# A two-layer hybrid mixer trunk: norm weight row unscaled and asked for ahead of x, first roots in two halves, bias turned later, second layer's cast ending at 4.7 periods

## The chip, the cores and the metric

The kernel runs on the 8 cores of one Trainium2 chip, each core on two of the sixteen sequences, with no exchange among the cores. The metric is the time on the device in microseconds, of the slowest core.

## The reference

Two layers over x (16, 2048, 1024), float32, with sixteen learned meta tokens in front of each sequence. One layer:

```python
h = rms_norm(x, g_pre)                  # x * rsqrt(mean(x*x) + 1e-6) * g_pre
proj = h @ w_in                         # 1024 -> 8448
ya = window_attention(q, k, v, sinks, rel_bias) * silu(ag)   # window 128, 8 heads on 2
yr = retention(rq, rk, rv) * silu(rg)   # 4 heads of 128, chunkwise recurrent, group norm
yc = (cb * conv3(cc * cx)) * silu(cg)   # depthwise, width 3
mixed = sum_g sigmoid(merge_g) * (y_g @ w_branch_g)
x = x + rms_norm(mixed @ w_out, g_post)
```

The attention adds a bias that depends on the distance only (32 buckets, 8 heads) to its scores. The output is the real tokens of the last layer.

## The kernel before

**Chunks and periods.** A core works through 16 chunks of 512 tokens (4 blocks of 128): 4 chunks of a sequence, 2 sequences, 2 layers. The sixteen meta tokens are a small chunk of their own in each layer, worked beside its first chunk; names with an m at the end (`hTm`, `qrTm`) are theirs. The work is software-pipelined: in one period the projections of chunk i run interleaved with the merge (merge gates `m`, branch projections `br`, output projection `o`) of chunk i-1. `period_units` lists a period's groups of matmuls. A `br` group counts half a position and all others one, so the first period has 42 positions (no merge yet), each later one with both parts 86, 1376 in all.

**The order by hand.** `make_order` gives each operation of each engine a position: that of the group of matmuls that it belongs to, plus a lag from the tables `LAG`, `S_AT`, `KV_AT` and others (`FIRST` for the first period). The sorted list is walked by every engine's program, and each engine takes its own kinds from it, in this order. So an instruction that waits holds back all that stands behind it on its engine. Slots for PSUM banks (8), x buffers (5) and others are dealt out along the same list (class `Slots`); a slot is waited for by a semaphore on its last reader.

**Normalization.** `norm(c, p, lead, q, step)` places, for a chunk: the x loads (`xl`, SyncE, L1911), the sum of squares of each block (`nsq`, ScalarE, L1185), nine small DVE instructions (`nrs`, L1377 then the steps of a Newton inverse root, L1334 to L1343) on the sums of all four blocks together, the multiplication by root and weight row (`nmul`, DVE, L1391), and the turn (`nT`, TensorE, L955, with `hTe` on ScalarE, L1195; from the sixth chunk on by a DMA transpose, `hD`). In the first period ScalarE's squares of the second chunk stand at positions 17.94 to 20.94, between the tanh (`gtA`, L1244) of the gate tiles. The sums are not divided by 1024; instead `gps` (DVE, L1366) multiplies the weight row `gpre` by 32 once per layer, and `nmul` waits for it. The row is loaded by `gpl` (SyncE, L1890), spread over 128 partitions; in the first layer the order of SyncE's queue is meta tokens, four x blocks, `gpre`, `cf`, `rotm`, `wcv`, `rot`, then the bias scratch (`Gscr`, L1883, and its reading back skewed into `mx`, L1886, which waits for the scratch).

```python
BG = (1.4, 5.0)
put(-46.2, "gpl", metas[0])
norm(metas[0], -50, 1.0, -40, 0.0)
norm(cur, -46.3, 1.0, -10, 1.5)
put(-46, "gps", metas[0])
```

**Weights.** The first chunk's tiles come as float32 from `w_packed` and are cast by POOL's queue (L1761) into a ring of 40 KB; SyncE stores each one as bf16 to HBM (`ws`, L1948), from where later chunks of the layer load it (L1938). The first nine fit the ring at once, and POOL's program starts them when the last x block of the first chunk is there; each further one waits for the last use and for the store of the tile in its place. The second layer's weights are cast from HBM to HBM on POOL's queue (`bg`, L1769), 38 transfers with positions spread by their offset over 1.4 to 5.0 periods (times 86). The last tile is `o1`.

**Bias.** Four matmuls with a flipped identity (`bT`, L945) turn `mx` into the bias tables, ScalarE copies them (`bTe`), and the softmax step (`sm`, DVE, L1531) waits for the last copy. `FIRST['bias']` is the position of the first, the others follow by 0.6. `FIRST['meta']` is the place of the meta tokens' scores behind the last q projection.

**Transposes.** From the sixth chunk on (`TURN` is 5) probabilities, keys, outputs and x are turned by DMA transposes on SyncE's queue (L1871); before it TensorE turns them. The keys' transposes (`kD`) stand at 17.7 to 25.2 of a period, the product that uses them (`kv`, L1092) from 31.1 on, the next chunk's x loads at 32.2. The merge of chunk 0 begins with the second period (L1151); its output projection is L1164.

Of the kernel before, what the change touches and what calls it, by code (L numbers as in the profile page):

```python
# [18 lines left out]
RMS_EPS = 1e-6  # L19
# [211 lines left out]
def norm_group(c, b, nreal):  # L231
# [5 lines left out]
BG = (1.4, 5.0)  # L237
# [8 lines left out]
         'meta': 13.0,  # L246
         'bld': -41.9,
         'bias': 9.0}
# [18 lines left out]
def spread(a, b, first=0.0, last=1.0):  # L267

    n = len(a)
    at = [(i, 0, j) for j, i in enumerate(range(n))]  # L270
    at += [(n * (first + (last - first) * (j + 0.5) / len(b)), 1, j) for j in range(len(b))]
    return [(a if w == 0 else b)[j] for _, w, j in sorted(at)]

# [25 lines left out]
def make_order(metas, reals):  # L299
# [6 lines left out]
    def put(pos, kind, c, a=None):  # L306
        jobs.append((pos, len(jobs), kind, c, a))

    def norm(c, p, lead, q, step):
# [4 lines left out]
        for k in range(RSQRT + 1):  # L314
            put(q - LAG["nrs"] + k * LAG["rstep"], "nrs", c, k)
# [72 lines left out]
    for i in range(len(reals) + 1):  # L388
# [5 lines left out]
        if cur is not None:  # L394
            lead = [metas[cur.l]] if cur.s == 0 and cur.k == 0 else []
            if i == 0:
                for b in range(2):
                    put(-99 + b, ("vset", "row")[b], None)
                put(-46.2, "gpl", metas[0])
                norm(metas[0], -50, 1.0, -40, 0.0)  # L400
                norm(cur, -46.3, 1.0, -10, 1.5)
                put(-46, "gps", metas[0])
# [105 lines left out]
        if i + 1 < len(reals):  # L508
# [3 lines left out]
            if new.s == 0 and new.k == 0:  # L512
                put(q - LAG["xl"] - 2.0, "gpl", metas[new.l])
                put(q - 7, "gps", metas[new.l])
                norm(metas[new.l], q - LAG["xl"] - .1, 5.0, q - 4, 0.0)
# [61 lines left out]
def build_program(nseq=2, nblk=16, depth=2):  # L577
# [132 lines left out]
    with es:  # L710
# [617 lines left out]
        def vector_program(e):  # L1328
# [34 lines left out]
            for kind, c, a in order:  # L1363
                if kind == "gps":
                    v.wait_ge(d_gp, 16 * (c.l + 1))
                    e.tensor_scalar(out=gpre[:], in0=gpre[:], scalar1=32.0, scalar2=None, op0=ALU.mult  # L1366
                                    ).then_inc(done["gps"], 1)
                elif kind == "gqs":
# [3 lines left out]
                elif kind == "nrs":  # L1372
                    r, nb = c.T, c.nb
                    st = nst[n_of.of[("nsq", c.i, 0, 0)][0]]
                    if a == 0:
                        v.wait_ge(*at("nsq", c, nb - 1))
                        ins = e.tensor_scalar(out=st[0:r, 4:4 + nb], in0=st[0:r, 0:nb], scalar1=1024.0 * RMS_EPS,  # L1377
                                              scalar2=None, op0=ALU.add)
                    else:
                        v.wait_ge(*at("nrs", c, a - 1))  # L1380
                        ins = rsqrt_step(a - 1, st[0:r, 8:8 + nb], st[0:r, 4:4 + nb], st[0:r, 12:12 + nb])
                    ins.then_inc(done["nrs"], 1)
                elif kind == "nmul":
# [4 lines left out]
                    v.wait_ge(*at("nrs", c, RSQRT))  # L1388
                    v.wait_ge(*at("gps", metas[c.l]))
# [354 lines left out]
        def pool_program(e):  # L1744
# [3 lines left out]
            for kind, c, a in order:  # L1748
                if kind == "w":
# [4 lines left out]
                    pl.wait_ge(*x_here("xl", reals[0], NB - 1))  # L1754
# [276 lines left out]
```

## Time and profile before

| | us |
|---|---|
| median of the runs shown | 2719.25 |
| the profiled execution | 2714.66 |
| its span on the slowest core | 2713.0 |
| TensorE (PE) busy in it | 2629.0 (97%) |
| VectorE (DVE) busy | 1893.9 (70%) |
| ScalarE (ACT) busy | 965.8 (36%) |
| GpSimd (POOL) busy | 700.5 (26%) |

The profile is of one execution, on the slowest of its cores, unless another core is named. Its times run from the first instruction of that core. In a row of the timeline the bracket holds how long the engine had stood idle before the instruction and what ended it. PE is TensorE's matmuls, SPq is SyncE's queue; an instruction that issues a DMA has the time of its issue, not of the transfer. PEclk is the granted clock of TensorE as a share of the full one (2.4 GHz; 0.5 is 1.2 GHz). x blocks are counted from 0 to 3.

### The profile page before, as it was taken

What the parts mean: (1) busy time and instruction counts of PE and PEld (TensorE: products, weight loads), DVE (VectorE), ACT (ScalarE), POOL (GpSimd) and SP (SyncE); (2) the same over time, 40 slices, a digit from 0 to 9 for tenths busy, and PEclk for the clock granted to TensorE, in tenths of its full rate; (3) what the DMA queues carried; (4) which work ended last, traced back from release to release, by engine and by line L of the source; (5) the groups of instructions that cost most, each with busy time, mean ns of one, the idle gap of its engine ahead of it and who ended that gap; (6) DMA issues with size and microseconds to landing.
All of it is one profiled execution on the core that took longest, in us unless ns stands there. A gap on an engine that the chain in (4) does not pass through costs nothing.

```text
span 2713.0 us, 54096 instructions; the slowest of 8 cores (2693.9 to 2713.0 us)
## 1 busy us (share of the span) xinstructions
PE 2629.0 (97%) x15496; PEld 1264.1 (47%) x15496; DVE 1893.9 (70%) x5206; ACT 965.8 (36%) x2059; POOL 700.5 (26%) x666
## 2 busy tenths in 40 slices
PE   5899999999999899999999999999999999999997
PEld 2455545445454444444444444444444444444443
DVE  4767858577585685957769585785857678585775
ACT  2444435243342333323343242333324233342322
POOL 1014133231333213233121322322233231323300
PEclk9899999999999999999999999999999999999999
DMA  9979878879799977768758686887858787686673
GB/s 197 222 191 236 250 176 215 245 194 233 199 218 242 223 229 203 205 207 216 214 185 214 198 235 205 230 236 202 199 190 231 217 216 232 200 192 217 184 218 120
DMA packets 345383, 572.12 MB, mean 211 GB/s; under 512 B 220992, under 2 KB 222024, under 8 KB 338568
## 3 DMA queue, kind: packets, MB, share of 16 engines
q1 hardware_dynamic: 327720, 523.51, 65.8%
q0 software_dynamic: 17376, 45.16, 11.7%
q8 instruction: 134, 2.20, 0.3%
q14 instruction: 153, 1.25, 0.2%
HBM read 507.10 MB, written 78.71 MB: 216 GB/s over the span
## 4 chain that ended last, share of the span: by engine, by line
PE 87%; DVE 5%; DMA 5%; issue 2%; POOL 0%; SPq 0%; DVEq 0%; ACT 0%; ACTq 0%; POOLq 0%
PE ps L974 58%; PE ps L1151 10%; PE ps L1164 8%; PE ps L1001 4%; DMA x<-x 2%; PE ps L1020 1%; PE ps L1052 1%; DVE f L1679 1%; DMA wr<-w_packed 1%; PE ps L988 1%; PE ps L1036 1%; DMA kt<-krT 1%; DVE h L1391 1%; DMA k<-k 1%; DVE f L1410 1%
## 5 line engine op out<-in xcount | busy, mean ns | idle before, releaser
L974 PE MATMUL ps<-hT,wr 128*128 128x512 bf16 x7808 | 1776.4, 381 | 13.1 <-DVE f L1679 10.4
L974 PEld LDWEIGHTS ps<-hT,wr 128*128 128x128 bf16 x7808 | 745.5, 98 | 879.4 <-issue 38.6
L1257 ACT ACTIVATE k<-ps 128x512 bf16<-128x512 f32 x384 | 228.4, 595 | 676.2 <-PE ps L974 670.1
L1679 DVE SCALAR_TENSOR_TENSOR f<-k,ps 128x512 f32<-128x512 bf16 x384 | 255.2, 684 | 173.5 <-PE ps L1151 170.5
L1531 DVE CUSTOM_DVE_ANT_0 f<-ps,bias,nsink 128x256 f32<-128x256 f32 (+2 forms) x520 | 214.6, 468 | 130.2 <-PE ps L1020 126.9
L1846 POOL TENSOR_TENSOR f<-f 128x512 f32<-128x512 f32 (+1 forms) x128 | 154.8, 1210 | 510.9 <-DVE f L1679 510.8
L1829 POOL TENSOR_SCALAR f<-u,wcv 128x512 f32<-128x512 bf16 x56 | 87.5, 1562 | 675.5 <-DVE u L1466 673.9
L1269 ACT ACTIVATE p<-f,ast 128x256 bf16<-128x256 f32 (+2 forms) x520 | 216.4, 488 | 96.9 <-DVE ast L1531 96.7
L1164 PE MATMUL ps<-wr,mx 128*128 128x512 bf16 x1024 | 228.9, 379 | 1.6 <-DVE mx L1699 1.6
L1244 ACT ACTIVATE f<-ps 128x512 f32<-128x512 f32 (+1 forms) x204 | 114.6, 570 | 209.9 <-PE ps L974 209.7
L1858 POOL TENSOR_TENSOR mx<-f 128x512 bf16<-128x512 f32 x120 | 161.4, 1345 | 66.5 <-DVE f L1679 57.8
L1501 DVE SCALAR_TENSOR_TENSOR f<-u,wcv,f 128x512 f32<-128x512 bf16 x64 | 79.9, 1249 | 109.3 <-POOL f L1829 109.2
L1164 PEld LDWEIGHTS ps<-wr,mx 128*128 128x128 bf16 x1024 | 99.1, 98 | 119.5 <-issue 2.9
L1151 PE MATMUL ps<-sag,wr 128*128 128x512 bf16 x512 | 133.2, 383 | 0.0
L1151 PE MATMUL ps<-cga,wr 128*128 128x512 bf16 x512 | 133.1, 383 | 0.0
L1818 POOL TENSOR_TENSOR qrT<-f 128x512 bf16<-128x512 f32 x60 | 76.4, 1274 | 215.5 <-DVE f L1410 215.5
L1151 PE MATMUL ps<-srg,wr 128*128 128x512 bf16 x512 | 131.5, 379 | 0.0
L1408 DVE TENSOR_TENSOR f<-ps,rot 128x512 f32<-128x512 f32 x128 | 88.1, 688 | 61.8 <-PE ps L974 59.8
L1323 ACT ACTIVATE junk<-ps 128x512 bf16<-128x512 f32 (+1 forms) x130 | 77.6, 597 | 149.9 <-PE ps L1164 149.9
L1251 ACT CAST k<-ps 128x512 bf16<-128x512 f32 (+1 forms) x72 | 38.9, 540 | 257.3 <-PE ps L974 257.3
L1001 PE MATMUL ps<-wr,hT 128*128 128x512 bf16 x512 | 120.7, 379 | 0.0
L1818 POOL TENSOR_TENSOR krT<-f 128x512 bf16<-128x512 f32 x60 | 76.0, 1267 | 145.8 <-DVE f L1410 145.8
(178 smaller groups left out, 2759.1 us busy)
## 6 DMA issues: line engine op xcount, KB each, us to landing
wr<-w_bf SPq DMA_DIRECT2D x285, 512.0 KB, 5.8
wr<-w_bf SPq DMA_DIRECT2D x120, 768.0 KB, 6.0
wr<-w_bf SPq DMA_DIRECT2D x45, 1024.0 KB, 6.5
wr<-w_bf SPq DMA_DIRECT2D x120, 384.0 KB, 5.4
x<-x SPq DMA_DIRECT2D x64, 512.0 KB, 7.9
x<-xs SPq DMA_DIRECT2D x64, 512.0 KB, 6.6
xs<-x SPq DMA_DIRECT2D x32, 512.0 KB, 8.3
out<-x SPq DMA_DIRECT2D x32, 512.0 KB, 6.5
```

Source lines behind the costliest of these rows:

```text
L974: ins = e.matmul(ps[slot[0]][:, 0:c.W], lhsT=w[:, k, col:col + 128], rhs=x[:, k, 0:c.W], start=(k == 0), stop=(k == 7))
L1001: ins = e.matmul(ps[slot[0]][0:r, :], lhsT=x[:, k, a * 128:a * 128 + r], rhs=w[:, k, :], start=(k == 0), stop=(k == 7))
L1151: ins = e.matmul(ps[slot[0]][:, 0:c.W], lhsT=w[:, 4 * g + k, :], rhs=x[:, k, 0:c.W], start=(k == 0), stop=(k == 3))
L1164: ins = e.matmul(ps[slot[0]][0:r, :], lhsT=x[:, k, b * 128:b * 128 + r], rhs=w[:, k, :], start=(k == 0), stop=(k == 7))
L1244: e.activation(out=fb[f[0]][:, 0:c.W], in_=ps[slot[0]][:, 0:c.W], func=AF.Tanh, scale=0.5).then_inc(done["gtA"], 1)
L1257: e.activation(out=k[:, 0:c.W], in_=ps[slot[0]][:, 0:c.W], func=AF.Tanh, scale=0.5).then_inc(done["tme"], 1)
L1269: ins = e.activation(out=pp[p[0]][0:r, j, 0:nk], in_=sf[j // 2][0:r, j % 2, 0:nk], func=AF.Exp, scale=-1.0, bias=st[0:r, 20 + j:21 + j])
L1531: ins = e.tensor_tensor_reduce(out=sf[hh][0:r, cc, 0:nk], in0=sc[hh][0:r, cc * 256:cc * 256 + nk], in1=bias[0:r, h, b0:b0 + nk], scale=-1. ...
L1679: e.scalar_tensor_tensor(out=fb[f[0]][:, 0:n], in0=k[:, 0:n], scalar=1.0, in1=ps[slot[0]][:, 0:n], op0=ALU.add, op1=ALU.mult).then_inc(don ...
L1818: e.tensor_tensor(out=buf(c, "krT" if nm == "rk" else "qrT")[:, h, 0:n], in0=A[:, 0:n], in1=B[:, 0:n], op=ALU.add).then_inc(done["rtB"], 1)
L1846: e.tensor_tensor(out=A[:, 0:n], in0=A[:, 0:n], in1=B[:, 0:n], op=ALU.add).then_inc(done["ms1"], 1)
L1858: e.tensor_tensor(out=(mxm if c.meta else mx)[:, a, 0:n], in0=A[:, 0:n], in1=B[:, 0:n], op=ALU.add).then_inc(done["ms2"], 1)
```

## The change

The factor 32 on the weight row goes (`gps`, one DVE instruction per layer): the first root step now divides the sums by 1024, with a second operation in the same instruction, and `nmul` waits for the row's load itself. The first layer's row is asked for ahead of the x blocks of the first chunk. The roots of the first chunk are made in two groups of two blocks, the second at 4.75 positions behind the first. POOL's first weight loads wait for x block 2 instead of 3. The bias is turned at 14.5 instead of 9.0, the meta tokens' scores in the first period stand 11.5 instead of 13.0 behind. At the second layer the meta tokens' roots, multiplication and turn stand 1.8 positions later. The second layer's cast is spread over 1.4 to 4.7 periods.

```diff
--- before.py
+++ after.py
@@ -234,7 +234,7 @@
     return b if b % 2 == 0 or alone else b - 1
 
 
-BG = (1.4, 5.0)
+BG = (1.4, 4.7)
 RSQRT = 8
 S_AT = [-0.58, 3.65, 6.51, 12.54, 17.84, 23.61, 33.74, 39.04]
 KV_AT = [1.18, 6.25, 24.69, 25.17]
@@ -243,9 +243,10 @@
 FIRST = {'S': [15.76, 18.29, 20.99, 23.5, 26.0, 31.0, 35.16, 35.65],
          'kv': [4.01, 8.93, 13.0, 15.5],
          'rS': [1.77, 4.67, 9.09, 10.49],
-         'meta': 13.0,
+         'meta': 11.5,
          'bld': -41.9,
-         'bias': 9.0}
+         'bias': 14.5,
+         'half': 4.75}
 
 
 def tile_of(nm, t):
@@ -272,6 +273,13 @@
     return [(a if w == 0 else b)[j] for _, w, j in sorted(at)]
 
 
+def root_groups(c):
+
+    if c.meta:
+        return [[0]]
+    return [[0, 1], [2, 3]] if c.r == 0 else [list(range(NB))]
+
+
 def period_units(cur, old):
 
 
@@ -311,8 +319,10 @@
         for b in range(c.nb):
             put(p + b * 0.01, "xl", c, b)
             put(p + lead + b, "nsq", c, b)
-        for k in range(RSQRT + 1):
-            put(q - LAG["nrs"] + k * LAG["rstep"], "nrs", c, k)
+        for bs in root_groups(c):
+            w = q - LAG["nrs"] + FIRST["half"] * (bs[0] > 0)
+            for k in range(RSQRT + 1):
+                put(w + k * LAG["rstep"], "nrs", c, (bs[0], k))
         for b in range(c.nb):
             put(q + b * step - LAG["nmul"], "nmul", c, b)
             if turn_of("nT", c, b) == "hD":
@@ -396,10 +406,9 @@
             if i == 0:
                 for b in range(2):
                     put(-99 + b, ("vset", "row")[b], None)
-                put(-46.2, "gpl", metas[0])
+                put(-46.4, "gpl", metas[0])
                 norm(metas[0], -50, 1.0, -40, 0.0)
                 norm(cur, -46.3, 1.0, -10, 1.5)
-                put(-46, "gps", metas[0])
                 put(-44, "once", None)
                 put(-43, "rtl", cur)
                 put(-42, "Lst", None)
@@ -511,8 +520,7 @@
             q = at[("m", (7, G_ORDER[2]))] + LAG["nT"] if old is not None else starts[-1] - 12.0
             if new.s == 0 and new.k == 0:
                 put(q - LAG["xl"] - 2.0, "gpl", metas[new.l])
-                put(q - 7, "gps", metas[new.l])
-                norm(metas[new.l], q - LAG["xl"] - .1, 5.0, q - 4, 0.0)
+                norm(metas[new.l], q - LAG["xl"] - .1, 5.0, q - 2.2, 0.0)
             norm(new, q - LAG["xl"], LAG["nsq"], q, LAG["nstep"])
     return jobs, tiles, uses, starts
 
@@ -1361,32 +1369,31 @@
             ins.then_inc(done["row"], 1)
 
             for kind, c, a in order:
-                if kind == "gps":
-                    v.wait_ge(d_gp, 16 * (c.l + 1))
-                    e.tensor_scalar(out=gpre[:], in0=gpre[:], scalar1=32.0, scalar2=None, op0=ALU.mult
-                                    ).then_inc(done["gps"], 1)
-                elif kind == "gqs":
+                if kind == "gqs":
                     v.wait_ge(d_gq, 16 * (c.l + 1))
                     e.tensor_scalar(out=gpost[:], in0=gpost[:], scalar1=32.0, scalar2=None, op0=ALU.mult
                                     ).then_inc(done["gqs"], 1)
                 elif kind == "nrs":
-                    r, nb = c.T, c.nb
+                    r = c.T
+                    b, k = a
+                    n = max(len(bs) for bs in root_groups(c) if bs[0] == b)
                     st = nst[n_of.of[("nsq", c.i, 0, 0)][0]]
-                    if a == 0:
-                        v.wait_ge(*at("nsq", c, nb - 1))
-                        ins = e.tensor_scalar(out=st[0:r, 4:4 + nb], in0=st[0:r, 0:nb], scalar1=1024.0 * RMS_EPS,
-                                              scalar2=None, op0=ALU.add)
-                    else:
-                        v.wait_ge(*at("nrs", c, a - 1))
-                        ins = rsqrt_step(a - 1, st[0:r, 8:8 + nb], st[0:r, 4:4 + nb], st[0:r, 12:12 + nb])
+                    if k == 0:
+                        v.wait_ge(*at("nsq", c, b + n - 1))
+                        ins = e.tensor_scalar(out=st[0:r, 4 + b:4 + b + n], in0=st[0:r, b:b + n],
+                                              scalar1=1024.0 * RMS_EPS, scalar2=1.0 / 1024.0, op0=ALU.add, op1=ALU.mult)
+                    else:
+                        v.wait_ge(*at("nrs", c, (b, k - 1)))
+                        ins = rsqrt_step(k - 1, st[0:r, 8 + b:8 + b + n], st[0:r, 4 + b:4 + b + n],
+                                         st[0:r, 12 + b:12 + b + n])
                     ins.then_inc(done["nrs"], 1)
                 elif kind == "nmul":
                     r = c.T
                     x = xb[x_of.of[("xl", c.i, a, 0)][0]]
                     st = nst[n_of.of[("nsq", c.i, 0, 0)][0]]
                     hh = h_of.of[(kind, c.i, a, 0)]
-                    v.wait_ge(*at("nrs", c, RSQRT))
-                    v.wait_ge(*at("gps", metas[c.l]))
+                    v.wait_ge(*at("nrs", c, (max(bs[0] for bs in root_groups(c) if bs[0] <= a), RSQRT)))
+                    v.wait_ge(d_gp, 16 * (c.l + 1))
                     v.wait_ge(*gone(hh))
                     e.scalar_tensor_tensor(out=hb[hh[0]][0:r, :], in0=x[0:r, :], scalar=st[0:r, 8 + a:9 + a],
                                            in1=gpre[0:r, :], op0=ALU.mult, op1=ALU.mult).then_inc(done["nmul"], 1)
@@ -1751,7 +1758,7 @@
                     if not (l == 0 and r_ == 0):
                         continue
                     kc, n, off = plan[nm]
-                    pl.wait_ge(*x_here("xl", reals[0], NB - 1))
+                    pl.wait_ge(*x_here("xl", reals[0], NB - 2))
                     for x in w_free[a]:
                         lk, lc, la = last_use[(tiles[x][1], tiles[x][2])]
                         pl.wait_ge(*at(lk, lc, la))
```

## Rows read from the trace of the kernel before

**Rows 1.** The page: span, and the chain that ended last by engine.
```profile
span 2713.0 us, 54096 instructions; the slowest of 8 cores (2693.9 to 2713.0 us)
...
PE 87%; DVE 5%; DMA 5%; issue 2%; POOL 0%; SPq 0%; DVEq 0%; ACT 0%; ACTq 0%; POOLq 0%
```
**Rows 2.** The view of the cores: span and mean granted clock of two of eight.
```profile
core 3: 2713.0 us, clock 0.991
core 4: 2703.0 us, clock 0.993
```
**Rows 3.** Waits of TensorE, whole span of core 3: us in total, times, longest.
```profile
PE ps L955 <- DVE h L1391: 30.5, 7, 22.0
...
PE ps L1092 <- DMA kt<-krT: 7.9, 3, 7.2
PE ps L1102 <- DVE qrTm L1419: 4.7, 1, 4.7
PE ps L945 <- DMA mx<-Gscr: 3.8, 1, 3.8
```
**Rows 4.** Timeline of core 3, 0 to 34 us: start, duration, engine, line, tiles.
```profile
12.93 1.06 ACT L1185 ACTIVATE junk<-x 128x1024 bf16<-128x1024 f32 x1 [1.41 <-DMA x<-x]
...
16.39 4.86 POOL L1761 DMA_DIRECT2D wr<-w_packed  x9 [13.52 <-DMA x<-x]
...
17.23 0.74 DVE L1366 TENSOR_SCALAR gpre<-gpre 128x1024 f32<-128x1024 f32 x1 [8.84 <-DMA gpre<-norm_pre]
...
21.83 0.15 DVE L1377 TENSOR_SCALAR nst<-nst 128x4 f32<-128x4 f32 x1
...
23.72 0.33 SPq L1948 DMA_DIRECT2D w_bf<-wr  x1
...
24.25 5.03 DVE L1391 SCALAR_TENSOR_TENSOR h<-x,nst,gpre 128x1024 bf16<-128x1024 f32 x4
...
31.69 3.57 PE L974 MATMUL ps<-hT,wr 128*128 128x512 bf16 x8 [1.05 <-ACT hT L1195]
```
**Rows 5.** Chain of waits of core 3, 0 to 130 us: its longest piece.
```profile
54.73 42.74 DMA x<-x
```
**Rows 6.** Busy us by stretch, core 3: PE, PEld, DVE, ACT, POOL; PEclk, DMA share, GB/s.
```profile
60.00:100.00 40.00, 32.37 (x251) 15.96 (x248) 27.14 (x86) 13.00 (x34) 3.16 (x6) 0.91 1.03 215
```
**Rows 7.** Timeline of ScalarE, 76 to 112 us: core 3, then core 5.
```profile
97.60 1.06 ACT L1185 ACTIVATE junk<-x 128x1024 bf16<-128x1024 f32 x1 [4.09 <-DMA x<-x]
...
94.02 1.06 ACT L1185 ACTIVATE junk<-x 128x1024 bf16<-128x1024 f32 x1 [2.74 <-DMA x<-x]
```
**Rows 8.** Line 1151 on TensorE, first and last start: core 3, then core 5.
```profile
L1151 PE MATMUL ps<-cgam,wr x32: 169/169/173, 184.6 to 275.8; 128*128 128x16 bf16 x32
...
L1151 PE MATMUL ps<-cgam,wr x32: 169/169/173, 178.7 to 269.9; 128*128 128x16 bf16 x32
```
**Rows 9.** Timeline of core 3, 870 to 930 us.
```profile
880.27 1.18 SPq L1871 DMA_TRANSPOSE kt<-krT  x1
...
895.12 1.20 SPq L1871 DMA_TRANSPOSE kt<-krT  x1
...
895.82 0.64 POOL L1769 DMA_DIRECT2D w_bf<-w_packed  x1
...
908.45 0.59 PE L1092 MATMUL ps<-Vr,kt 128*128 128x128 bf16 x4 [7.21 <-DMA kt<-krT]
```
**Rows 10.** Busy time by stretch, core 3, columns as in rows 6.
```profile
1245.00:1270.00 25.00, 20.77 (x115) 9.33 (x114) 22.57 (x51) 6.78 (x15) 10.90 (x8) 0.93 0.46 131
1260.00:1265.00 5.00, 4.53 (x23) 1.95 (x24) 4.18 (x13) 0.27 (x1) 0.81 (x1) 0.66 0.01 3
...
910.00:920.00 10.00, 10.00 (x44) 4.17 (x43) 5.20 (x15) 2.90 (x7) 2.53 (x2) 0.88 0.94 284
```
**Rows 11.** Timeline of core 3, 1236 to 1275 us.
```profile
1257.33 0.69 DVE L1366 TENSOR_SCALAR gpre<-gpre 128x1024 f32<-128x1024 f32 x1
...
1260.47 0.35 PE L955 MATMUL ps<-ident,h 16*128 16x16 bf16 x8 [4.23 <-DVE h L1391]
```

## The prediction, made before the changed kernel was run

> **What bounds the kernel now.** I read the page first: the chain that ended last is 87% TensorE [rows 1], so only places where TensorE stands still, or runs at half speed after standing still, can give time back. The view of the cores says which core counts: the slowest is core 3 with 2713.0 us, then core 4 with 2703.0 is near [rows 2]. The waits of TensorE on core 3 name what this change can reach [rows 3]: 30.5 us for the normalized x (22.0 of it the start of the program), 7.9 us for a transposed key block, 4.7 us for the meta tokens' rotated queries, 3.8 us for the bias in `mx`. The timeline then places them: the start [rows 4], the middle at 908 us [rows 9], the turn of the layers at 1260 us [rows 11].
>
> **The start: what moves.** Before, DVE's in-order program puts the scaling of `gpre` (L1366) ahead of every root. Its row lands last, so DVE idles 8.84 us and scales at 17.23; the nine root steps of the first chunk run from 21.83 to 24.25 (2.4 us, 0.27 each) and the four multiplications take 5.03, to 29.28; the first real matmul is at 31.69, 2.4 behind [rows 4]. After, the row is asked for ahead of the four x blocks. The row (spread over 128 partitions) and the four blocks are 512 KB each on one queue, so I let them swap landing slots: block 2 now lands where block 3 did (the fourth of the five, about 16), block 3 where the row did, about 17.2, block 1 where block 2 did, about 12.9. DVE then has: scaling gone; meta roots and multiplication done by 12.5; roots of blocks 0 and 1 from 14.1 (12.93 plus its square of 1.2) to 16.5; multiplication 0 to 17.8; then the first root step of blocks 2 and 3, which waits for the square of block 3 at 18.4; by the positions (-11.24, -11.1, -11.04) multiplication 1 stands between this step and the other eight: 18.7, 19.9, 22.0; multiplications 2 and 3 end at 24.5. Against 29.28 that is 4.8 us sooner, and the first real matmul comes at 26.9. In two halves the roots issue nine instructions more (2.4 us), in DVE's idle time before block 3 lands; without that cover they would cost 2.4.
>
> The weight loads on POOL now wait for block 2 instead of block 3, and block 2 lands in block 3's old slot: their start stays at about 16.4, less at most 1.3. The first weight tile had landed when its store was issued at 23.72 [rows 4]; it is needed at about 25.4, so 1.7 us of cover is left, and if it lands later it takes that much of the 4.8.
>
> **The bias.** Its four matmuls move from position 9.0 to 14.5, 5.5 positions later (a position is about 1.95 us: 2713 us over the 1376 of the order). The 3.8 us wait for `mx` [rows 3] goes, TensorE being about 9 us short of it at the new place. What is late next there is DVE: three rotation multiplications and an addition of 0.69 us each per tile against 1.9 us of matmul. Of the two gains, 4.8 and 3.8, up to 8.6 us reach the ag projections; nothing is doubled.
>
> **Where this gain goes.** I take it at 0.5 us of 8.6, and this is the main choice of the forecast. ScalarE's order has the four squares of the second chunk's x blocks at positions 17.9 to 20.9, between the tanh of the gate tiles; ScalarE stands at each until its block has landed. On core 3 the chain of waits goes through one piece, the last of these blocks: 42.74 us from its issue at 54.73 [rows 5]. The DMA engines are full from 60 to 100 us (share 1.03) [rows 6]: in order come the nine weight loads beside the bias, then the stores of those weights, then x. Nothing in that order waits for TensorE's progress, and the weight loads start no sooner. So the last block still lands at 97.60, and ScalarE, nine microseconds early, stands nine microseconds longer. The argument is across the cores: the square starts at 97.60 on core 3 and 94.02 on core 5 [rows 7], the first matmul of the merge is at 184.6 and 178.7 [rows 8]: 87.0 and 84.7 behind. The same two rows on all eight cores give 84.7 to 87.0, while the start of the first real matmul differs by 2.8 us among them. The end of the first period hangs on this landing. Ends: -8.6 if it doesn't bind, and on the other side +6, if the block lands later (rival C). The 0.5 is the meta tokens' exponentials and transposes (11.5 for 13.0), of which one group leaves the crowded stretch behind the landing.
>
> The Trainium skill has a rule against the earlier start of the weights ("DMA: Bandwidth & Descriptors", Queues, rings and completion order): each DMA engine takes turns, a packet at a time, among the queues that have work. By it the first chunk's last x block would share with the weights. By the row, the slots above, POOL's issue is 1.2 us ahead of the last x block's landing, so it would cost at most 1.2 us of a gain that is lost anyway; the sum stays.
>
> **The cast of the second layer.** The casts lie at 1.4 periods plus a share by offset. The last one (1 MB written, offset 95.35%) was at position 415.6, 29.6 into the sixth period; now it is 391.0, 5.0 into it. POOL issued it at 895.82, 0.7 behind the fourth key transpose at 895.12; the transpose landed only as TensorE went on at 908.45, after 7.21 us [rows 9]. The clock fell to 0.88 over the next 10 us, 1.2 lost, and with the 1.5 us before 910 half lost, 2.0 in all [rows 10]. The transposes through DMA begin with the sixth period (TURN is 5), and every other cast near a key transpose falls before it, where TensorE turns; so the new places of the others (rv at 31.8 of the fourth, m7 at 28.3 of the fifth) hit none. The last cast goes 24.6 positions or some 47 us earlier, about 849; at some 16 us it is through before the first key transpose at 880.27 [rows 9]. Ends: -9.2 and 0 (the x loads that follow, or another cause). I take -9.2 on core 3; on the other seven the same wait is 0.0 to 5.2 us, so they gain less and the slowest core may change.
>
> **The turn of the layers.** TensorE waits 4.23 us for the meta tokens' x; just before, DVE had scaled `gpre` for 0.69 [rows 11]. The clock then was 0.66 over 5 us, 1.7 lost [rows 10]. Now the scaling is gone, and roots, multiplication and turn stand 1.8 positions later, behind three branch groups and one m group of TensorE (some 4.6 us) which cover the wait. Upper end: 4.2 + 1.7 = 5.9. But DVE is busy 22.57 of the 25 us around it [rows 10], and the branch results keep their banks until DVE has multiplied them. It can be at most 0.7 plus the 2.4 idle us ahead: 3.1. Lower end: 0.7. I take 3.1, the busy row being the nearest.
>
> **The sum.** Core 3: 2713.0 - 0.5 - 9.2 - 3.1 = 2700.2; core 4, without the transpose's wait, 2703.0 - 0.5 - 3.1 = 2699.4. The slowest core gives 2700, 12.8 less. The profiled execution took 2714.66 with 1.7 around the span, and is 4.6 below the median of the runs shown, 2719.25; so the same 12.8 off the median: **2706.5 us**.
>
> **The rivals.**
> A, the forecast, 0.61.
> B, the start's gain stays (the last x block doesn't bind, or is drawn forward with the rest): 8.1 more, 2698. For it: the waits attribute only some 2.6 us to that place on core 3. Against: the eight distances above. Chance 0.14. The Trainium skill would have it so ("Perfetto Trace Analysis", Optimization Strategies): relieve the engine that the matmul engine waits for, here DVE, and matmul goes on; by that the sum is this rival's.
> D, the cast isn't what held the transpose (the four x loads are asked for in the same stretch), so it doesn't do what it is moved for: 9.2 less of gain, 2715.5. For it: two cores have the cast in the same place and hardly a wait. Chance 0.16.
> C, slower: the weights asked for early hold back SP's ring. Place: the last x block of the second chunk. On core 3 it lands 81.2 us behind the first weight issue (97.60 less 16.39). Each us more pushes the merge by one; if it lands 13 us later, past 110.6, the gain is eaten, and at 16 the time is 2722. Against: the ring holds the same bytes when the weights start. Chance 0.05.
> The rest, 0.04, is scatter of the slowest core.
>
> **Numbers.** Range 2695 to 2720: it takes in B and D and most of the scatter; the forecast alone would be 2701 to 2711. A measurement of this kernel tells about 2% from no change, 54 us: no case goes so far. Same 0.98, faster 0.01, slower 0.01.
>
> **What would show it.** Right: scaling gone, first real matmul at 26 to 28 us on core 3, no wait on `mx`; ScalarE's idle before the four squares grown by about 8 us and the last square still near 97 us; the merge 85 to 87 behind it; no wait over 2 us for a key transpose near 905; the 4.2 us wait at the turn under 2, with some waits for DVE behind it. Wrong: the last square well before 93 us and the merge with it (B), a key transpose that still waits in the sixth period (D), or the square after 105 (C).

## The result, and the profile after

Over all runs compared, the changed kernel stands at 0.997 of the kernel before (95% interval 0.9958 to 0.9982): some 8.2 us of 2718.9, where 12.8 were forecast. Its median is 2709.17 us against the 2706.5 predicted. The profiled execution took 2712.99 us.

The page and the view of the cores, of the changed kernel:

```profile
span 2711.3 us, 54106 instructions; the slowest of 8 cores (2695.8 to 2711.3 us)
...
PE 83%; DVE 6%; DMA 6%; issue 2%; SPq 2%; POOL 0%; DVEq 0%; ACT 0%; ACTq 0%; POOLq 0%
```
```profile
core 3: 2698.1 us, clock 0.992
core 4: 2696.6 us, clock 0.992
...
core 7: 2711.3 us, clock 0.994
```

Core 3 is 14.9 us shorter than in [rows 2], core 4 6.4 shorter, and core 7 (2697.7 before) is now the slowest. So the slowest core did change, and one core's gain is not the kernel's. The waits of TensorE on core 3:

```profile
PE ps L963 <- DVE h L1398: 21.8, 6, 12.5
PE ps L1060 <- DVE sag L1583: 8.1, 1, 8.1
PE ps L982 <- DVE f L1733: 4.3, 1, 4.3
```

Against [rows 3] the 22.0 of the start became 12.5, and the waits for `kt`, `qrTm` and `mx` have left the head of the list. Two lines are new, and no step of the prediction has them. The start, core 3 (answers to [rows 4]):

```profile
12.27 1.06 ACT L1193 ACTIVATE junk<-x 128x1024 bf16<-128x1024 f32 x1 [4.25 <-DMA x<-x]
...
15.12 0.17 DVE L1383 TENSOR_SCALAR nst<-nst 128x2 f32<-128x2 f32 x1 [2.81 <-ACT junk L1193]
...
16.28 4.75 POOL L1768 DMA_DIRECT2D wr<-w_packed  x9 [13.42 <-DMA x<-x]
...
22.30 2.48 DVE L1398 SCALAR_TENSOR_TENSOR h<-x,nst,gpre 128x1024 bf16<-128x1024 f32 x2 [0.18 <-DVE nst L1351]
...
27.19 3.57 PE L982 MATMUL ps<-hT,wr 128*128 128x512 bf16 x8 [1.05 <-ACT hT L1203]
```

DVE ends its four multiplications at 24.8 instead of 29.3, and real work begins 4.5 us sooner on this core, 3.7 on the mean of the eight (30.8 before, 27.1 after). Then ScalarE's last square of the second chunk, and the first matmul of the merge, core 3 (answer to [rows 7, 8]):

```profile
94.38 1.06 ACT L1193 ACTIVATE junk<-x 128x1024 bf16<-128x1024 f32 x1 [3.54 <-DMA x<-x]
```
```profile
L1159 PE MATMUL ps<-cgam,wr x32: 169/169/173, 178.0 to 269.2; 128*128 128x16 bf16 x32
```

The merge is 83.6 us behind that square. Over eight cores the first merge is at 180.4 us before and 179.6 after. The lead can be followed along TensorE's matmuls for the meta tokens (`hTm,wr`), as means of the eight cores: the sixteenth group starts at 88.1 us before and 79.2 after, 9.0 ahead; the eighteenth at 93.0 and 92.4. In between stand ScalarE's squares. Together ScalarE stood 4.7 us per core at the four of them before, and 11.7 after, 7.1 more.

The fifth period, 700 to 870 us, is where the new waits stand. TensorE, SP's queue, POOL and DVE of core 3, changed kernel:

```profile
802.46 0.60 PE L1060 MATMUL ps<-Vx,pT 128*128 128x65 bf16 x8 [8.10 <-DVE sag L1583]
830.75 9.43 PE L982 MATMUL ps<-hT,wr 128*128 128x512 bf16 x36 [4.31 <-DVE f L1733]
```
```profile
786.71 15.77 SPq L1878 DMA_TRANSPOSE hT<-h  x1
806.19 13.67 SPq L1878 DMA_TRANSPOSE hT<-h  x1
819.96 0.82 SPq L1918 DMA_DIRECT2D x<-x  x1
```
```profile
777.91 0.56 POOL L1776 DMA_DIRECT2D w_bf<-w_packed  x1
781.18 1.60 POOL L1776 DMA_DIRECT2D w_bf<-w_packed  x3
792.48 0.53 POOL L1776 DMA_DIRECT2D w_bf<-w_packed  x1 [9.70 <-DMA w_bf<-w_packed]
803.87 0.62 POOL L1776 DMA_DIRECT2D w_bf<-w_packed  x1 [10.86 <-issue]
```
```profile
800.69 1.29 DVE L1398 SCALAR_TENSOR_TENSOR h<-x,nst,gpre 128x1024 bf16<-128x1024 f32 x1 [10.13 <-DMA hT<-h]
829.25 0.75 DVE L1746 SCALAR_TENSOR_TENSOR x<-f,zst,x 128x512 f32<-128x512 f32 x1 [8.66 <-DMA x<-x]
```

Read from the bottom up. DVE's multiplication for the sixth chunk waits for a buffer `h` that a transpose through DMA still reads; behind it in DVE's order is the multiplication that TensorE's attention needs, so TensorE waits 8.10. The transposes hold SP's queue for 15.77 and 13.67 us. The x loads behind them are asked for late, DVE waits 8.66 for one, and TensorE 4.31. POOL had asked for six casts from 778 to 804. In the kernel before, POOL asked for four at once and for no other until 836, and the same two transposes were shorter:

```profile
787.31 2.12 POOL L1769 DMA_DIRECT2D w_bf<-w_packed  x4
```
```profile
792.40 4.97 SPq L1871 DMA_TRANSPOSE hT<-h  x1
801.38 7.57 SPq L1871 DMA_TRANSPOSE hT<-h  x1
```

Two measures serve the experiments. **Milestones**: the first start of the merge's line on TensorE in each period, mean of eight cores of one profile; their differences are period lengths. **Mean of cores**: the mean span of the eight cores, over the runs compared. The metric is the slowest core, which stands 5 to 11 us above it. Runs in which the cores of a die show a lower clock than the others are left out, which leaves three for a50_square_later, four for a50_x_early and six to nineteen for each of the others.

| kernel | ratio to before (95%) | mean of cores | mean slowest | first merge | 4th to 5th | 5th to 6th | 7th to 8th |
|---|---|---|---|---|---|---|---|
| before | 1 | 2702.4 | 2713.8 | 180.4 | 167.7 | 163.4 | 165.3 |
| changed | 0.9970 (0.9958-0.9982) | 2700.9 | 2708.7 | 179.6 | 179.4 | 157.9 | 161.7 |
| a_cast50 | 0.9979 (0.9965-0.9993) | 2697.5 | 2707.4 | 177.4 | 169.0 | 162.7 | 162.2 |
| b_cast47 | 0.9993 (0.9981-1.0005) | 2705.3 | 2711.8 | 179.5 | 177.7 | 159.5 | 165.1 |
| a50_square_later | 0.9936 (0.9912-0.9960) | 2687.1 | 2696.5 | 170.7 | 169.3 | 164.4 | 162.3 |
| a50_x_early | 0.9945 (0.9922-0.9968) | 2688.8 | 2699.8 | 168.5 | 169.9 | 162.9 | 161.8 |
| b_square_later | 0.9981 (0.9965-0.9996) | 2699.2 | 2708.6 | 176.2 | 170.4 | 163.7 | 165.1 |
| a50_square_bias9 | 0.9987 (0.9972-1.0002) | 2698.6 | 2708.2 | 178.3 | 172.4 | 163.3 | 162.4 |
| a50_turn_back | 0.9988 (0.9965-1.0010) | 2699.8 | 2709.7 | 177.8 | 167.3 | 162.6 | 163.3 |
| a47_square_later | 0.9960 (0.9939-0.9982) | 2693.2 | 2700.0 | 170.7 | 176.0 | 158.5 | 161.8 |
| a_tail_square_later | 0.9943 (0.9924-0.9962) | 2689.4 | 2697.2 | 170.5 | 177.7 | 159.5 | 162.4 |
| a47_square_gated | 0.9962 (0.9948-0.9976) | 2693.1 | 2702.3 | 171.1 | 177.0 | 160.6 | 161.7 |
| a_tail_gated | 0.9969 (0.9953-0.9984) | 2697.2 | 2703.3 | 170.1 | 167.4 | 173.4 | 162.0 |
| a_tail_gated_x | 0.9953 (0.9937-0.9969) | 2694.2 | 2699.4 | 166.8 | 168.2 | 175.4 | 161.8 |

The kernel before was run again beside each of three sets of experiments and gave a mean of cores of 2702.4, 2702.3 and 2701.4. The row of the changed kernel comes from a fourth set, for which the kernel before has times but no spans of cores; its times there were 2.8 to 4.7 us longer than in the other three. So the changed kernel's mean of cores, 2700.9, may be that much too high beside the other rows, and its ratio is the safer figure. Kernels with the same code up to there differ by up to 2.2 us at the first merge. Differences below 2 us in the first merge or the mean of cores are not read. The stretch from the seventh to the eighth merge is steadier: 161.7 to 162.4 in all kernels with the whole change at the turn, 165.1 to 165.3 in those without.

### The profile page after: what moved, and what is told of

It is laid out like the page before. It is cut to its first block, busy times and chain, and to the rows that moved or that the text cites. A ratio compares the mean times of both kernels' runs of the same rounds, so it can differ in the third digit from the quotient of the medians.

```text
span 2711.3 us, 54106 instructions; the slowest of 8 cores (2695.8 to 2711.3 us)
## 1 busy us (share of the span) xinstructions
PE 2625.0 (97%) x15496; PEld 1262.5 (47%) x15496; DVE 1888.4 (70%) x5213; ACT 964.9 (36%) x2059; POOL 699.7 (26%) x666
## 4 chain that ended last, share of the span: by engine, by line
PE 83%; DVE 6%; DMA 6%; issue 2%; SPq 2%; POOL 0%; DVEq 0%; ACT 0%; ACTq 0%; POOLq 0%
PE ps L982 56%; PE ps L1159 10%; PE ps L1172 8%; PE ps L1009 4%; DMA x<-x 2%; DVE f L1686 1%; DMA w_bf<-wr 1%; PE ps L1028 1%; PE ps L1060 1%; DMA wr<-w_packed 1%; SPq L1878 1%; PE ps L996 1%; PE ps L1044 1%; DVE h L1398 1%; DMA k<-k 1%
## 5 line engine op out<-in xcount | busy, mean ns | idle before, releaser
L1686 DVE SCALAR_TENSOR_TENSOR f<-k,ps 128x512 f32<-128x512 bf16 x384 | 254.8, 684 | 165.1 <-PE ps L1159 157.9
L1865 POOL TENSOR_TENSOR mx<-f 128x512 bf16<-128x512 f32 x120 | 161.8, 1348 | 64.1 <-DVE f L1686 55.3
L1415 DVE TENSOR_TENSOR f<-ps,rot 128x512 f32<-128x512 f32 x128 | 88.1, 688 | 61.5 <-PE ps L982 58.7
```

The costliest lines, as they stand in the source:

```text
L1686: e.scalar_tensor_tensor(out=fb[f[0]][:, 0:n], in0=k[:, 0:n], scalar=1.0, in1=ps[slot[0]][:, 0:n], op0=ALU.add, op1=ALU.mult).then_inc(don ...
L1865: e.tensor_tensor(out=(mxm if c.meta else mx)[:, a, 0:n], in0=A[:, 0:n], in1=B[:, 0:n], op=ALU.add).then_inc(done["ms2"], 1)
```

## The experiments

**The cast, taken back and alone.** a_cast50 is the changed kernel and b_cast47 the kernel before, each with one line exchanged, in a_cast50 as shown and in b_cast47 the other way:

```diff
-BG = (1.4, 4.7)
+BG = (1.4, 5.0)
```

> The changed kernel with the casts back at 5.0 periods. Theory T (the moved cast trades waits: it ends the key transpose's wait in the sixth period, up to 7 us on a core, and costs waits of 4 to 14 us around 795 to 835 us, behind the transposes of x through DMA of the fifth period): the wait for the key transpose is back near 900, the waits at 795 and 830 are gone, and the time is 2 to 6 us below the changed kernel's 2709, so 2703 to 2707. Theory D (the waits at 795 and 830 come from something else, such as the shift of the order at the start): they stay, the transpose's wait comes back, and the time is 3 to 7 us above 2709.

> The kernel before with the casts alone moved to 4.7 periods. By theory T the wait for the key transpose near 900 goes, new waits of 4 to 14 us in all stand at 795 to 835, and the time is 0 to 6 us above the kernel before (2719), no gain. By the prediction's own step the slowest core gains up to 9 us, so some 2711 to 2714. The start, the bias and the turn of the layers are as before: waits of 3.8 us on mx and 4.2 us at the turn stay.

Both sides of the trade are there. With the casts at 5.0 the wait for `kt` is back on all eight cores (1.1 to 5.1 us), the wait on line 1733 is gone everywhere, and that on line 1583 stays on three cores (7.1, 3.5, 4.8). With the casts alone at 4.7, the fifth period is 10.0 us longer and the sixth 3.9 shorter. On the mean of cores the moved cast costs 2.9 us in the kernel before; in the changed one the 3.4 us stand between two sets of runs that differ by about as much. The slowest core does not show it: 2.0 us less in the one, 1.3 more in the other, and the interval of b_cast47 takes in no change. My price for a_cast50, 2 to 6 below the changed kernel, missed.

**The second chunk's squares and x loads.** Both kernels have the casts at 5.0:

```diff
-            norm(new, q - LAG["xl"], LAG["nsq"], q, LAG["nstep"])
+            norm(new, q - LAG["xl"], LAG["nsq"] + (3.0 if new.r == 1 else 0.0), q, LAG["nstep"])
```
```diff
+            early = 16.94 if new.r == 1 else 0.0
+            norm(new, q - LAG["xl"] - early, LAG["nsq"] + early, q, LAG["nstep"])
```

> The changed kernel with casts at 5.0 and the four squares of the second chunk three positions (some 6 us) later in ScalarE's order. If ScalarE standing at these squares is what holds back TensorE (and not the landing itself), the stands of 1.7 to 3.5 us before each square shrink, the merge begins up to 6 us earlier than in its partner with casts at 5.0 alone, and the time falls by as much. If what binds is the landing, with roots and multiplications right behind it, the merge begins at the same time or up to 6 us later, and the time is 0 to 5 us above the partner.

> The changed kernel with casts at 5.0 and the second chunk's four x loads asked for 16.94 positions earlier, ahead of the stores of the first weights in SyncE's queue, squares where they were. If the landing of the last of these blocks is what holds the end of the first period, the squares no longer stand, the merge begins 4 to 8 us earlier on every core, and the time falls by 4 to 8 us against the partner with casts at 5.0 alone. If the DMA queues as a whole bind, the weight stores and what reads them back come later by the same bytes (2 MB, some 6 us at the rate of that stretch) and nothing is gained: merge within 2 us of the partner's.

Both take the mean of cores down, by 10.4 and 8.7 us against a_cast50, and the first merge by 6.7 and 8.9. The first is the telling one. Its last square and its merge on core 3:

```profile
94.75 1.06 ACT L1193 ACTIVATE junk<-x 128x1024 bf16<-128x1024 f32 x1 [3.70 <-DMA x<-x]
```
```profile
L1159 PE MATMUL ps<-cgam,wr x32: 169/169/173, 171.7 to 262.9; 128*128 128x16 bf16 x32
```

The block lands where it did (94.75 against 94.38) and ScalarE still waits 3.70 for it, yet the merge is 77.0 us behind instead of 83.6. All eight cores agree: 75.2 to 77.4, against 83.5 to 85.0 in a_cast50. The merge still follows the landing: the last square starts between 90.8 us (core 5, merge at 165.9) and 98.2 (core 0, merge at 175.3), and waits for its block on every core. What the edit changed is how much comes behind the landing. With the squares at their old place, ScalarE's tanh and copies of the gate groups stood behind them and waited too. TensorE waits for their results: on core 3 of the changed kernel 2.38 us at 82.10 for `sag`, which DVE makes from the tanh. In the stretch 60 to 120 us of core 3 (busy time by engine, granted clock, DMA), changed kernel, then a50_square_later:

```profile
60.00:120.00 60.00, 48.43 (x391) 24.58 (x389) 44.75 (x186) 28.48 (x78) 4.22 (x8) 0.89 1.01 232
```
```profile
60.00:120.00 60.00, 52.85 (x443) 27.82 (x439) 48.73 (x204) 32.87 (x87) 4.74 (x9) 0.89 1.02 225
```

TensorE gets 443 matmuls into it instead of 391, at the same clock and the same full DMA engines. (In a_cast50, the partner with casts at 5.0, core 3 has 422, at a clock of 0.94, and was itself an early core with its merge at 173.6. On this one core the edit gives only 1.9 us; the 6.7 are the mean of the eight.) In a50_x_early no square waits (the last is at 80.6 to 84.5 us), and the first merge is at 167 to 170 on all cores: the DMA engines had room to bring these blocks earlier. The merge is again 84.8 to 86.4 us behind the last square, although this square waited for nothing.

**The same squares in the kernel before.** The first of the two edits, applied to the kernel before:

> The kernel before, with the four squares of the second chunk three positions later in ScalarE's order and nothing else. In the changed kernel this edit let the mean merge start fall from some 178.5 to 170.7 us. Theory E (ScalarE's stand at the squares ate the start's gain, and the kernel before is held by its own later start, some 8 us behind): the merge here begins at 177 to 180 us against 180 of the kernel before, and the time is 0 to 3 us lower. Rival S (the stand held the kernel before as much, and the start's gain is worth nothing at all): the merge begins at 171 to 174, and the time falls by 6 to 9 us.

No square waits there any more, and still the merge is at 176.2: 4.2 us gained, between the two theories; the mean of cores is 3.1 lower. The changed kernel with the same edit is at 170.7, 5.5 ahead. At the eighteenth group of the meta tokens' matmuls it is 8.6 us ahead (91.9 and 83.3), where without the edit 0.5 was left. So the lead gets past the first of the squares whole, and 5.5 us of it reach the merge (ScalarE still stands 3.6 us per core at the squares, mostly the last), instead of 0.8 to 1.7 (below), which is within the scatter of 2.2. The kernel before was itself held there by some 4 us.

**The bias.** a50_square_later with one entry back:

```diff
-         'bias': 14.5,
+         'bias': 9.0,
```

> The changed kernel, casts at 5.0, squares three positions later, the four matmuls of the bias back at position 9.0. Partner: the same with the bias at 14.5, first merge at 170.7 us, mean 2687.1. If the bias's wait of 3 to 4 us comes back and passes through now that ScalarE's stand is gone: merge 173 to 175, mean 2690 to 2691. If the later bias is worth nothing: merge within 1 us, mean within 1.5 us.

The merge is 7.6 us later and the mean of cores 11.5 us higher, some two and three times what I expected. The first matmul of the bias, core 5, here and in the kernel before:

```profile
52.66 0.58 PE L953 MATMUL ps<-mx 128*128 128x512 bf16 x1 [8.64 <-DMA mx<-Gscr]
```
```profile
53.39 0.38 PE L945 MATMUL ps<-mx 128*128 128x512 bf16 x1 [2.93 <-DMA mx<-Gscr]
```

Real work had begun at 30.77 us there and at 24.31 here. The other cores are alike: on their mean this matmul starts at 53.9 before and at 53.5 here. So with the bias at 9.0 everything gained at the start turns into a longer wait for `mx`. The fair partner for the start alone is b_square_later, which has neither the new start nor the later bias: its first merge is at 176.2 against 178.3 here and its mean of cores 2699.2 against 2698.6. The start alone gains nothing. What the later bias alone would give in the kernel before, no run tests. Of the 11.5 us, the merge accounts for 7.6 and the fifth period for 3.1 more (172.4 against 169.3).

**The turn of the layers.** The changed kernel with casts at 5.0, and:

```diff
-                norm(metas[new.l], q - LAG["xl"] - .1, 5.0, q - 2.2, 0.0)
+                norm(metas[new.l], q - LAG["xl"] - .1, 5.0, q - 4, 0.0)
```

> The changed kernel with casts at 5.0 and the second layer's meta roots, multiplication and turn back at their old place, four positions ahead, so that of the change at the turn only the lost scaling of gpre is left. The stretch from the seventh to the eighth merge took 165.3 us before and 162.2 with the change. If the shift by 1.8 positions carries the gain: it takes 164 to 165, with a wait of 3 to 4 us at 1260. If the scaling carries it: 162 to 163, with a wait under 2 us. Time 0 to 3 us above the partner with casts at 5.0 and the shift (2709).

The stretch is 165.3 us before, 163.3 with only the scaling gone, 162.2 with the shift as well: by these single profiles the scaling carries 2.0 and the shift 1.1, with 2.6 us of the 4.2 us wait left on most cores in the kernel with the scaling alone. In the time the shift's part (2.3 on the mean of cores) is within the scatter.

**Where the moved casts charge.** All with the squares later.

> The changed kernel as it is (casts at 4.7 periods), squares of the second chunk three positions later. Its partner with casts at 5.0 had a mean of 2687 over the cores and stood at 0.9936 of the kernel before. If the moved casts cost the same wherever the first period ends (10 us in the fifth period, 4 to 5 given back in the sixth), the mean over the cores is 3 to 6 us above the partner's, and the ratio 0.994 to 0.996. If the price hung on the phase at which the casts met the loads, the mean is within 1.5 us of it.

Fifth period 6.7 us longer than with the casts at 5.0, sixth 5.9 shorter, mean of cores 6.1 higher: the trade of the two periods doesn't hang on where the first period ends. In these two profiles it nets only 0.8 us, so the 6.1, which compares six runs with three, is not explained by it in full.

```diff
+        at_bg = lo + (hi - lo) * (plan[nm][2] / total)
+        if at_bg > 374.3:
+            at_bg = 374.2 + (at_bg - 374.2) * 0.406
```

> The changed kernel with squares three positions later, casts on the 5.0 line up to the fourth branch tile, and only the last six pressed together so that the last one stands at position 391.0, as in the changed kernel. Theory F (the price of the moved casts is paid by the transposes of x through DMA at positions 350 to 362, which the denser line of casts meets, while the wait of the key transpose is cured by the last cast's place alone): no waits of over 2 us at 795 and 830, none for the key transpose, the fifth period as long as with casts at 5.0 (167 to 169 us from merge to merge), the sixth 158 to 160; the mean over the cores 3 to 5 us below the partner with casts at 5.0 (2687), so 2682 to 2684. Rival G (what costs is any crowding of casts, wherever): waits of 5 to 10 us move to the place of the pressed casts, 850 to 890, and the mean is 2687 to 2695.

Theory F fell. The fifth period is 177.7, though the casts up to position 374 stand where they stood. POOL and SP's queue, core 3:

```profile
771.88 2.12 POOL L1779 DMA_DIRECT2D w_bf<-w_packed  x4
781.12 0.53 POOL L1779 DMA_DIRECT2D w_bf<-w_packed  x1 [7.12 <-DMA w_bf<-w_packed]
786.24 0.53 POOL L1779 DMA_DIRECT2D w_bf<-w_packed  x1 [4.59 <-DMA w_bf<-w_packed]
```
```profile
777.64 21.92 SPq L1881 DMA_TRANSPOSE hT<-h  x1
```

The reason is that a position is not a time. POOL has no other instruction between an addition that starts at 770.67 us and a copy at 786.77, so it issues every cast placed there at once, four in one burst and each further one as an earlier one lands. Two casts that had stood behind a copy on POOL (379.6 and 385 on the 5.0 line) now joined this burst, and the third transpose held the queue for 21.92 us. The mean of cores, 2689.4, is in rival G's range, but G's waits at 850 to 890 did not come; the price was paid in the fifth period again.

The number of casts beside the third and fourth transposes of x goes with how long these two hold SP's queue. Their sum, mean of eight cores, from every profile of the study:

| casts issued from 10 us before the third to the end of the fourth | kernels | third and fourth transpose together, us |
|---|---|---|
| four, at once | seven: before, a_cast50, a50_square_later, a50_x_early, b_square_later, a50_square_bias9, a50_turn_back | 13.2 to 14.2 |
| six | four: changed, b_cast47, a47_square_later, a_tail_square_later | 22.1 to 24.6 |
| none (the hold below) | three: a47_square_gated, a_tail_gated, a_tail_gated_x | 2.9 to 3.2 |

So the four casts of the kernel before already cost it something there: its core 4 has a transpose of 12.32 us and a wait of 4.8 for `sag`. The last kernels hold the casts back:

```diff
+        if 348.0 < at_bg < 365.0:
+            gate.append(j)
+            at_bg = 365.0 + 0.01 * j
...
+                    if a == gate[0]:
+                        pl.wait_ge(*turned("nT", reals[5], NB - 1))
```

a_tail_gated adds a line that presses the casts behind 379.6 together, the last at 391.0.

> The changed kernel (casts at 4.7), squares three positions later, and the casts of b2 to b5 (positions 348 to 363) held until the sixth chunk's fourth transpose of x through DMA has landed. Partner: the same without the hold, mean over the cores 2693.2, fifth period (fourth to fifth merge) 176.0 us. Theory H (the burst of casts, four at once, slows the transposes of x, each 12 to 21 us instead of 4): each of these transposes takes under 8 us, the waits at 795 to 830 go, the fifth period is 167 to 169, the sixth stays near 159, and the mean is 2684 to 2688. Rival R (the transposes are late for another reason, such as the weight loads around them, or the casts' bytes have to go somewhere): the fifth period stays over 173, or the casts held back cost as much behind, and the mean is 2691 or more.

> The changed kernel on the 5.0 line, squares three positions later, the two casts at 358 and 363 held for the same landing, and the casts from the fifth branch tile on pressed together, the last at 391.0. Theory H: fifth period 166 to 168 us (169.3 with casts at 5.0 and no hold), sixth 158 to 160 (164.4), mean over the cores 2679 to 2683, ratio 0.990 to 0.993. Rival R: the pressed casts cost 5 to 10 us in the sixth period, mean 2687 or more.

Of theory H the first half holds cleanly. A transpose with no burst beside it, a47_square_gated, core 1:

```profile
782.48 1.22 SPq L1885 DMA_TRANSPOSE hT<-h  x1
```

1.22 to 2.15 us for the fourth on all cores, against 5.9 to 17.4 without the hold. The edit touches POOL's casts alone, so they are what made these transposes long. The second half fell: nothing is gained. In a47_square_gated the held casts are issued from 788 to 820 us and TensorE then waits for weights; in a_tail_gated the fifth period is down to 167.4, near the forecast, and the sixth is 173.4, with one wait of 12.50 us on core 1 (7.5 to 13.1 over the eight) for a transpose of `p` behind the pressed casts. TensorE on core 1, one row of each kernel:

```profile
837.61 3.57 PE L987 MATMUL ps<-hT,wr 128*128 128x512 bf16 x8 [5.97 <-DMA wr<-w_bf]
```
```profile
882.19 0.60 PE L1067 MATMUL ps<-Vx,pT 128*128 128x65 bf16 x8 [12.50 <-DMA pT<-p]
```

The DMA engines are full there (a_tail_gated, core 1, the third stretch with TensorE's clock at 0.83):

```profile
820.00:860.00 40.00, 40.00 (x212) 18.96 (x211) 16.46 (x26) 11.85 (x22) 19.34 (x22) 1.00 0.98 204
860.00:900.00 40.00, 27.50 (x144) 11.99 (x143) 19.09 (x52) 8.75 (x21) 8.78 (x7) 0.83 1.03 221
```

> The kernel of the run before this, with the second chunk's x loads asked for 16.94 positions earlier as well. Each of the two edits alone brought the first merge from 178 to 170.7 and 168.5 us. If ScalarE's stand is the only thing that they relieve: the merge is at 167 to 171, and the time within 2 us of the run before this. If they relieve two things: the merge is at 163 to 166 and the time 3 to 6 us lower.

The merge comes at 166.8, 3.3 us ahead of a_tail_gated, and the mean of cores is 3.0 lower: mostly one stand that both edits relieve, with some left over. The sixth period is 175.4 here as well.

The lowest ratio of the study is that of the changed kernel with its casts back at 5.0 and the second chunk's squares three positions later: 0.9936 of the kernel before, about 17 us less, twice what the change gave. Its interval overlaps those of a50_x_early and a_tail_square_later, so which of the three is the fastest is open.

## Why the prediction came out as it did

- **The start**: right on core 3. First real matmul forecast at 26.9, measured at 27.19; POOL's issue at 16.4, measured 16.28; the last multiplication's end at 24.5, measured 24.8. The mean of the eight cores gained 3.7 us there, one less than the 4.8.
- **The bias**: the wait on `mx` went, as forecast. But the sum 4.8 + 3.8 treated the two as separate gains. The run with the bias at 9.0 shows that they are not: the early start is worth nothing to TensorE without the later bias. The size behind the two was right: 9.0 us at the sixteenth group of the meta tokens, where 8.6 were forecast.
- **Where this gain goes**: the amount was right as far as it can be told (0.5 of 8.6 kept; the first merge of before and b_cast47, 180.0 on average, against 178.3 of the changed kernel, a_cast50 and a50_turn_back gives 1.7, within the scatter of 2.2). So was the mechanism for this kernel: the last block landed as late as before (its square at 95.8 on the mean of cores, 95.3 before), and ScalarE stood longer, by 7.1 us on the mean where some 8 were forecast. On core 3 it was 4.9. What the argument lacked is why so much stands behind the landing. It took the eight distances of 84.7 to 87.0 as the sign that the landing binds. They are a property of ScalarE's order: an edit of three positions cut them to 75.2 to 77.4 with the blocks landing where they did, and in a50_x_early they are 84.8 to 86.4 behind a square that waited for nothing. A constant distance between two events shows that one path joins them, not which link of it is the tight one; the wait in the bracket of the square shows that.
- **The cast**: the term of 9.2 failed. Its first half held, as the `kt` wait left every core of the changed kernel (in b_cast47 1.8 us of it stays on core 4). POOL issued the last cast at 864.9 us on core 3, though, not at the 849 of the forecast. The failing step is that the new places "hit none": it looked for key transposes alone. The sixth chunk's transposes of x through DMA, positions 350 to 362, stand in the fifth period, and the casts that moved with the last one were issued beside them. Measured: 10.0 us more there, 3.9 less behind (milestones of b_cast47), and 2.0 us less on the slowest core over the runs.
- **The turn**: right, 3.1 forecast and 2.9 to 3.6 in the milestones of the kernels that have it, with the 2.2 us wait behind it now for POOL's `qrT`. Of the two parts the scaling gave more than the 0.7 of its row.
- **The sum**: 12.8 forecast, 8.2 measured. Without the cast's term the forecast would have been 3.6; a_cast50, which has just that, measured 0.9979, or 5.7. So the cast brought some 2.5 of its 9.2 (2.0 by b_cast47), and the intervals don't tell either from none. On the mean of cores it is a loss of 2.9 by b_cast47. The total came within 3 us of the forecast's median, and by luck in part: a term of 9.2 gave a quarter of itself, and the terms beside it gave 5.7 where 3.6 were forecast. Core 3 too comes out near its forecast (2698.1 for 2700.2) by other parts: its first merge is 6.6 us earlier and its sixth period 11.1 shorter, and its fifth is 16.2 longer. Why the slowest core doesn't pay it stays open: the slowest stands 11.4 us above the mean in the kernel before, 6.5 in b_cast47, 7.8 in the changed kernel and 9.9 in a_cast50, so the new place goes with less spread, and no run tests what makes the spread.
- **Rivals**: B did not happen. D, that the cast isn't what holds the transpose, is refuted: the wait goes with the cast moved (changed kernel) and comes back with it moved back (a_cast50). C did not happen: the last square stood at 91 to 99.4, near where it was.

Without casts beside it, a transpose of x held SP's queue for as little as 1.22 us; beside a burst of casts the same instruction held it for up to 21.92. The Trainium skill ("Advanced Engine Details and Errata", DMA Advanced Topics) says that on TRN2 a transposing DMA is as fast as a plain one; no run here sets a transpose against a plain DMA of the same size. The Trainium skill's rule that a DMA engine takes turns among its queues ("DMA: Bandwidth & Descriptors", Queues, rings and completion order) agrees with the direction, more queued casts and slower transposes; the turns themselves no trace here shows.

## What to carry to other kernels

Before moving background transfers, list every DMA in the new stretch that an engine waits for soon, of all kinds, and work out when the issuing engine will really reach them: an engine with nothing else in its order issues them in one burst. Holding them back only moved the price here, where the DMA engines were full behind the hold as well. Where an in-order engine stands for a transfer, look at what is queued behind it: moving the waiting instruction a few places gave as much here as asking for the transfer earlier (10.4 and 8.7 us on the mean of cores, which the scatter doesn't separate). And two gains on one path are not added before asking whether one of them is what lets the other through.

## What the runs showed of the hardware

A transpose of a 128x1024 tile through DMA occupied SP's queue for 1.2 to 3.0 us when no cast was beside it (third and fourth, three kernels with the hold). Beside four casts issued at once by POOL the longer of the third and fourth transposes took 4.4 to 16.8 us on a core, and beside six 12.0 to 21.9. Most of these casts were branch tiles of 0.4 MB written. `mx`, a table read back from memory, lands at some 53 us on core 5 whether TensorE gets there at 44.0 (52.66 less 8.64) or at 50.5 (53.39 less 2.93).
